# Moving three stick-breaking head pairs into the value projection, and a 512-column form of three output projections

### What is the reference?

```python
def sb_mixer(h, w_in, w_out):
    q, k, v = jnp.split(h @ w_in, 3, axis=-1)
    q, k, v = heads(q), heads(k), heads(v)          # 16 heads of 64
    def block(args):                                # 128 queries at a time
        idx, q_blk = args
        z = jnp.einsum('bhtd,bhsd->bhts', q_blk, k).astype(jnp.float32) * scale
        mask = s_pos[None, :] < t_pos[:, None]
        sp = jnp.where(mask, jax.nn.softplus(z), 0.0)
        rem = lax.cumsum(sp, axis=3, reverse=True) - sp
        weights = jnp.where(mask, jnp.exp(jax.nn.log_sigmoid(z) - rem), 0.0)
        return jnp.einsum('bhts,bhsd->bhtd', weights.astype(v.dtype), v)
    return o @ w_out

# elsewhere: y = gla_mixer(...) ends in o @ w_out, the hybrid layer in mix @ w_out,
# and each result is added to the residual x.  The state-space branch (S5) needs
# tables of cos/sin of n*theta for its 2048 states.
```

### Which lines change?

Pairs 1 and 2 of the heads get their products, softplus and sums in the value projection, as pair 0 had; pair 1 its exponential and bound too. The value halves accumulate in banks 6, 7 and 2, 3. The loop behind the projection starts at pair 3 and does the outputs of pairs 0 and 1 in its first turn. S5 steps on VectorE are left out beside the first four tiles and the last three, and what remains is done around the softplus results of pairs 0 and 1; eight of the sixteen S5 angle rows stay beside the value packets, eight go to ScalarE in turns 4 to 7 of the loop. In `add_projection` the two matmuls with the high weights become one over both halves of the activations (2 x 256 columns into one whole bank), and VectorE adds the second half of the bank in an instruction of its own.

```diff
-S5_ANGLES_FROM, S5_ANGLES_EACH = 17, 3
+S5_ANGLES_AT = {18: (0, 3), 22: (3, 6), 23: (6, 8)}
...
+def mm_both(k, pe, n, bank, arrives=None, leaves=None):
+    hi, lo = (p.rearrange("p (c m) -> p c m", c=DC) for p in parts_of(k, n))
+    halves = k.ps[:, bank, :].rearrange("p (a t) -> p a t", a=2)
+    for c in range(DC):
+        if arrives is not None:
+            pe.wait_ge(arrives[0], arrives[1] + c + 1)
+        pe.matmul(halves, hi[:, c, :], k.xs[:, :, c, 0:SEQ], start=(c == 0), stop=False, skip_group_check=True)
+        last = pe.matmul(k.ps[:, bank, 0:SEQ], lo[:, c, :], k.xs[:, 0, c, 0:SEQ], start=False, stop=(c == DC - 1),
+                         skip_group_check=True)
+        if leaves is not None and c < DC - 1:
+            last.then_inc(leaves, 1)
+    return last
...
-            mm_packet(k, pe, packet + n, tile(n), arrives=arrives, leaves=k.xs_free if n == 7 else None
-                      ).then_inc(k.tile_done, 1)
+            mm_both(k, pe, packet + n, bank[n], arrives, k.xs_free if n == 7 else None).then_inc(k.tile_done, 1)
...
         def add(n):
             dve.wait_ge(k.tile_done, packet + n + 1)
+            k.dve(dve.tensor_tensor(k.x[:, n, META:TOK], k.ps[:, bank[n], SEQ:2 * SEQ], k.x[:, n, META:TOK], ALU.add))
+            k.dve.settle(dve)
             dve.tensor_tensor(tile(n), tile(n), k.x[:, n, META:TOK], ALU.add).then_inc(k.dve_emptied, 1)
...
+    v_bank = ((6, 7), (2, 3))
...
-            if n == 15:
-                softplus(0)
-            if n == 19:
-                weights(0)
-            elif n >= S5_ANGLES_FROM:
-                first = S5_ANGLES_EACH * (n - S5_ANGLES_FROM - (n > 19))
-                s5_angles(k, act, first, first + S5_ANGLES_EACH)
-        for p in range(1, PAIRS + 1):
+            if n in (15, 16, 21):
+                softplus({15: 0, 16: 1, 21: 2}[n])
+            elif n in (19, 20):
+                weights(n - 19)
+            elif n in S5_ANGLES_AT:
+                s5_angles(k, act, *S5_ANGLES_AT[n])
+        for p in range(3, PAIRS + 1):
...
-            if p > 1:
-                weights(p - 1)
+            weights(p - 1)
+            if 4 <= p < 8:
+                s5_angles(k, act, 2 * p, 2 * p + 2)
...
+            if n == 8:
+                turned_dve(k, dve, cq)
...
-            beside(S5_BESIDE)
+            if 4 <= n < 13:
+                beside(S5_BESIDE)
...
-        turned_dve(k, dve, cq)
         kept(0)
+        beside(2 * S5_BESIDE)
+        kept(1)
+        beside(10 ** 9)
         for half in range(2):
...
             if half == 0:
                 bounded(0)
-            beside(5 * S5_BESIDE)
-        beside(10 ** 9)
+                bounded(1)
+            if half == 0:
+                kept(2)
...
-        for p in range(1, PAIRS + 2):
+        for p in range(3, PAIRS + 2):
...
-            if p >= 2:
-                dve.wait_ge(k.sb_av, 2 * (p - 1))
-                split(k, dve, p - 2, ps[:, 6 + p % 2, 0:SEQ]).then_inc(k.mix_ready, 1)
-            for _, step in tables[p - 1:p]:
+            for g in (0, 1) if p == 3 else (p - 2,):
+                dve.wait_ge(k.sb_av, 2 * (g + 1))
+                split(k, dve, g, ps[:, 6 + g % 2, 0:SEQ]).then_inc(k.mix_ready, 1)
+            for _, step in tables[0:2] if p == 3 else tables[p - 2:p - 1]:
...
         tiles.wait_emptied(pe, 8)
         products(0)
-        for half in range(2):
...
-            if half == 0:
-                sums(0)
+        tiles.wait_emptied(pe, 13)
+        products(1)
+        values(0, 0, 4)
+        sums(0)
+        sums(1)
+        values(1, 0, 2)
+        products(2)
+        values(1, 2, 4)
+        sums(2)
         tiles.wait_emptied(pe, 19)
-        for p in range(1, PAIRS + 2):
+        for p in range(3, PAIRS + 2):
             if p < PAIRS:
                 products(p)
-            if 2 <= p <= PAIRS:
+            if p == 3:
+                outputs(0)
+            elif p <= PAIRS:
                 sums(p - 1)
-            if p >= 2:
-                outputs(p - 2)
+            outputs(p - 2)
```

More of the change, by code:

```diff
@@ L932, in add_projection, with wide_packets @@
     k.x_mode, k.late = "projected", packet + 7
-def wide_packets(k, pe, n0, banks, free):
-    for j in range(4):
+def wide_packets(k, pe, n0, banks, free, lo=0, hi=4):
+    for j in range(lo, hi):
         if j == 0:
@@ L1402, in _ @@
             for t in range(2):
-                dve.tensor_scalar(vt[:, t, half * 512:(half + 1) * 512], ps[:, 2 * half + t, :], k.rcol[:, t:t + 1],
+                dve.tensor_scalar(vt[:, t, half * 512:(half + 1) * 512], ps[:, v_bank[half][t], :], k.rcol[:, t:t + 1],
                                   None, ALU.mult).then_inc(k.dve_emptied, 1)
@@ L1411, in _ @@
                           gains[:, GAIN["norm1"] * DC:(GAIN["norm1"] + 1) * DC], ALU.mult).then_inc(k.gains_made, 1)
-        for p in range(1, PAIRS + 2):
+        for p in range(3, PAIRS + 2):
             if p < PAIRS:
                 kept(p)
-            if 2 <= p <= PAIRS:
+            if p <= PAIRS:
                 bounded(p - 1)
-            if p >= 2:
-                dve.wait_ge(k.sb_av, 2 * (p - 1))
-                split(k, dve, p - 2, ps[:, 6 + p % 2, 0:SEQ]).then_inc(k.mix_ready, 1)
-            for _, step in tables[p - 1:p]:
+            for g in (0, 1) if p == 3 else (p - 2,):
+                dve.wait_ge(k.sb_av, 2 * (g + 1))
+                split(k, dve, g, ps[:, 6 + g % 2, 0:SEQ]).then_inc(k.mix_ready, 1)
+            for _, step in tables[0:2] if p == 3 else tables[p - 2:p - 1]:
                 step()
@@ L1466, in outputs, with values, free @@
                           ).then_inc(k.sb_av, 1)
+        def values(half, lo, hi):
+            def free():
+                tiles.wait_emptied(pe, 15)
+            wide_packets(k, pe, p0 + 16 + 4 * half, v_bank[half], free, lo, hi)
         tiles.wait_emptied(pe, 8)
         products(0)
-        for half in range(2):
[L1471 to L1474, removed]
-            if half == 0:
-                sums(0)
+        tiles.wait_emptied(pe, 13)
[7 more added lines that the diff above has]
+        sums(2)
         tiles.wait_emptied(pe, 19)
-        for p in range(1, PAIRS + 2):
+        for p in range(3, PAIRS + 2):
             if p < PAIRS:
                 products(p)
-            if 2 <= p <= PAIRS:
+            if p == 3:
+                outputs(0)
+            elif p <= PAIRS:
                 sums(p - 1)
-            if p >= 2:
-                outputs(p - 2)
+            outputs(p - 2)
     k.mixes += DC
```

### Where does the old version spend its time?

One profiled execution on the slowest core, in us unless ns is written; L12 is line 12 of the kernel. 1 busy time (PEld: TensorE's weight loads), 2 busy tenths in 40 slices (PEclk: granted clock), 3 DMA queues, 4 the chain that ended last, 5 costly groups with the idle time before them and its releaser, 6 DMA issues.

```text
span 1953.0 us, 29595 instructions
## 1 busy us (share of the span) xinstructions
PE 1811.7 (93%) x10037; PEld 1377.8 (71%) x10040; DVE 1147.1 (59%) x2460; ACT 953.4 (49%) x1765; POOL 1223.0 (63%) x708
## 2 busy tenths in 40 slices
PE   8999999999999998899999999999999877777787
PEld 7999889999999987799998878974444322222222
DVE  5444554444544476654457775566667666677664
ACT  5444656444644456654448444554444444444443
POOL 8888666888788877288887962534443443343431
PEclk9999999999999999999999999999999999999999
DMA  7555444655565655156664441499999999999996
GB/s 265 187 186 186 151 152 130 194 184 189 174 190 187 185 162 171 42 185 188 187 185 135 123 152 48 151 354 421 421 421 421 421 421 411 422 420 422 421 410 288
DMA packets 98267, 486.36 MB, mean 249 GB/s; under 512 B 11888, under 2 KB 12912, under 8 KB 65152
## 3 DMA queue, kind: packets, MB, share of 16 engines
q1 hardware_dynamic: 60304, 213.20, 34.6%
q0 software_dynamic: 36864, 268.45, 33.2%
q10 hardware_dynamic: 1008, 3.54, 0.5%
HBM read 484.10 MB, written 1.05 MB: 248 GB/s over the span
## 4 chain that ended last, share of the span: by engine, by line
PE 70%; DMA 15%; ACT 7%; DVE 5%; issue 2%; POOL 1%; DVEq 0%; ACTq 0%; POOLq 0%
PE ps L810 16%; DMA arena<-uv_tab,arena 15%; PE ps L2566 10%; PE ps L177 10%; PE ps L179 9%; PE ps L178 9%; PE ps L808 7%; PE ps L2511 1%; ACT arena L2440 1%; DVE arena L2747 1%; PE ps L813 1%; POOL arena L2617 1%; PE ps L1735 1%; ACT L2432 1%; ACT split L211 0%
## 5 line engine op out<-in xcount | busy, mean ns | idle before, releaser
L536 POOL TENSOR_TENSOR split<-raw,split 128x1024 fp32r<-128x1024 f32 x358 | 858.1, 2404 | 305.2 <-ACT split L211 299.9
L211 ACT ACTIVATE split<-raw 128x1024 fp32r<-128x1024 f32 x382 | 404.7, 1063 | 502.8 <-PE ps L179 292.3
L2566 PE MATMUL ps<-arena 128*128 128x512 f32 x1024 | 495.8, 617 | 104.4 <-ACT arena L2440 103.5
L2617 POOL DMA_INDIRECT arena<-uv_tab,arena x256 | 268.2, 1048 | 388.4 <-PE ps L2566 353.3
L810 PE MATMUL ps<-xs,split 128*128 128x512 f32 x1344 | 470.5, 393 | 0.0
L2566 PEld LDWEIGHTS ps<-arena 128*128 128x128 f32 x1024 | 181.1, 191 | 406.4 <-ACT arena L2440 253.9
L808 PE MATMUL ps<-xs,split 128*128 128x256 f32 x1176 | 328.5, 279 | 0.0
L810 PEld LDWEIGHTS ps<-xs,split 128*128 128x128 f32 x1344 | 247.0, 188 | 43.5
L177 PE MATMUL ps<-xs,split 128*128 128x256 f32 (+1 forms) x800 | 229.3, 287 | 5.1 <-DVE arena L1376 2.1
L808 PEld LDWEIGHTS ps<-xs,split 128*128 128x128 f32 x1176 | 221.1, 188 | 6.9
L178 PE MATMUL ps<-xs,split 128*128 128x256 f32 (+1 forms) x800 | 225.5, 282 | 0.0
(11 more groups left out here) (413 smaller groups left out, 2610.8 us busy)
## 6 DMA issues: line engine op xcount, KB each, us to landing
raw<-wstream SPq DMA_DIRECT2D x393, 512.0 KB, 3.6
over_split<-wstream SPq DMA_DIRECT2D x8, 512.0 KB, 7.5
arena<-uv_tab,arena POOLq DMA_INDIRECT x256
arena<-small SPq DMA_DIRECT2D x1, 1195.0 KB
arena<-xT SPq DMA_DIRECT2D x1, 1024.0 KB, 6.6
arena<-keys ACTq DMA_DIRECT2D x1, 1024.0 KB, 6.7
arena<-rows ACTq DMA_DIRECT2D x1, 512.0 KB, 4.3
over_h<-wstream SPq DMA_DIRECT2D x1, 512.0 KB, 8.7
```

Of the source, the lines that this page charges most:

```text
L211: act.activation(parts_of(k, m)[0], raw_slot(k, m), ACT.Copy).then_inc(k.hi_done, 1)
L536: pool.tensor_tensor(lo, raw_slot(k, n), hi.bitcast(F32), ALU.subtract).then_inc(k.lo_done, 1)
L2566: last = pe.matmul(ps[:, banks[t][0] + i, :], diag[:, n % 4, :], ring[n % NS][:, D + i * 512:D + (i + 1) * 512], start=False, stop=ends, s ...
L2617: pool.indirect_dma_start(ring[n % NS], None, ins["uv_tab"], bass.IndirectOffsetOnAxis(ap=ids[:, b, s:s + 1], axis=0)).then_inc(k.px_in[n ...
```

### How long did it take before?

| | before |
|---|---|
| median of 3 runs | 1954.33 us (1954.24 to 1954.7) |
| profiled execution | 1954.75 us, span 1953.0 us |
| PE busy | 1811.7 us (93%) |
| DVE busy | 1147.1 us (59%) |
| ACT busy | 953.4 us (49%) |
| POOL busy | 1223.0 us (63%) |
| share of the chain that ended last | PE 70%, DMA 15%, ACT 7%, DVE 5%, issue 2%, POOL 1% |

### Did it help?

Faster: a run takes 0.53% less time than it did.

The changed kernel takes 1944.28 us (median of 6 runs, 1943.5 to 1945.89) against 1954.62 us before (median of 6, 1954.24 to 1956.31): a ratio of 0.9947, 95% interval 0.9937 to 0.9956, or 10.3 us (8.6 to 12.3). The profiled execution took 1945.37 us, its span 1943.5 us.

A forecast was written before the change was run, and what follows sets the result against it. TensorE was taken to bound the stages around the loop, a chain of products, softplus, exponential, products the loop itself. Terms -9.9 - 1.5 - 1.9 + 5.8 + 1.0 = -6.5 us gave 1947.8 us, range 1944.8 to 1951.2.

The forecast's parts named there:

- the waits at the first tiles: First four query tiles: without S5 steps beside them, most of the 2.1 us wait for their eviction goes; -1.9 us.
- the cost of the moved work: Value projection: products and sums of pairs 1 and 2 cost their full TensorE time, 2 x 2.9 = 5.8 us.
- the output projections: Three output projections: 512-column matmuls save at best 0.5 us each, the second addition delays about as much; counted zero.
- Dropping two turns: Loop over head pairs: starting at pair 3 drops 9.9 us; later turns stay at 4.4 us.
- a wait of 1.5 us: Value projection: the wait for the last value eviction is covered by the sums of pair 2; -1.5 us.
- VectorE's fuller first turn: First turn of the loop: VectorE gets two splits and two table steps more; +1.0 us allowed.
- The gain lasts to the end: Behind the loop: TensorE holds everything there, so the gain should last to the end of the kernel.
- The way to a slower kernel: Five remaining turns 1 us longer each, value projection stalled 6 us by late weight copies: +4.5 us; slower given 0.03.

### Why was the prediction wrong?

The prediction said 1947.8 us, between 1944.8 and 1951.2; the kernel took 1944.28 us. The direction held and so did the mechanism in the main; the size did not: 6.5 us of gain were forecast, 10.3 us measured (8.6 to 12.3). What failed is the sum. Three of its terms gave too small a gain: the waits at the first tiles (-1.9 us, measured -2.6), the cost of the moved work (+5.8 us, measured +5.3) and the output projections (0, measured -0.7). Together they are 2.0 us of the missing 3.8. The other 1.8 us stood in no term, and no run locates them.

**The main cause.** Two turns of a loop in which TensorE waits were moved to a place where it does not. The products of pairs 1 and 2 left the loop, and with them the 9.95 us between pair 1's and pair 3's products, during which TensorE's records covered 6.10 us and its clock was at half for part of the time (0.83 on average). In the value projection the same work costs its bare length, 5.3 us. This pays only together with the second part of the change, which keeps the small S5 table steps of VectorE (fillers put between its evictions, the copies that free TensorE's result banks) away from the first four and the last three tiles of queries and keys. From the norm ahead of the stage to the feed-forward stage behind its output projection the changed kernel is 8.2 us shorter, and with the old output projections put back it still is 7.9 us shorter and takes 1945.23 us. These 7.9 us are made up of 2.6 us by which pair 0's products start earlier, less 3.8 us by which the value projection grew, and 9.0 us by which the loop shrank.

**Dropping two turns, -9.9 us: right.** The loop from its start to pair 7's products went from 27.62 to 18.65 us, 9.0 us less; the difference to 9.9 is the late turn told below. Of the 9.95 us some 3.4 were at half clock, in which executions differ: in a second execution of the kernel before the same stretch took 10.63 us.

**The cost of the moved work, +5.8 us: too high by 0.5.** The prediction took a turn's 3.76 us of busy TensorE of the loop and subtracted 0.9 for the outputs, for each of two pairs. But a busy time in a sparse stretch is not the time the work takes in a dense one: a record of 0.28 us stands where starts are 0.12 us apart, and each short burst in the loop ends with such a tail. In the dense stream of the changed kernel the products of pairs 0 and 1 run from 744.60 to 746.20 us and their sums from 757.46 to 760.89 us, by their starts, or 1.6 + 3.4 = 5.0 us for two pairs. Pair 2 stands alone and costs more (its products take 0.86 us to the next matmul, its sums 1.9 us). As a whole the value projection grew by 30.49 - 26.68 = 3.8 us while a wait of 1.5 us in it went, so the two moved pairs cost 5.3 us there; the prediction made the growth 4.3.

**VectorE's fuller first turn, +1.0 us: right, with some luck.** The first turn of the shortened loop gives VectorE two splits (writing the attention outputs as high and low parts) and two table steps more. With the old projections put back the loop has one turn of 5.39 us at full clock, behind a stretch in which VectorE does this work without a pause and takes a softplus result 1.5 us after it was ready. In the changed kernel's own trace the long turn (5.40 us) is one turn earlier, its granted clock is 0.68, and the chain goes through TensorE's sums at half clock; VectorE's lateness is hidden behind that. Either delay costs 1.0 us, and they did not add up.

**The waits at the first tiles, -1.9 us: too low by 0.7, and the spacing misread.** Without S5 steps beside the first four query tiles, pair 0's products start 2.6 us earlier, counted from the norm ahead of the stage, and with nothing but the spacing changed the kernel before took 1951.6 us against 1953.63. That, however, is the smaller part of it. With the S5 steps put back behind all evictions, the otherwise changed kernel took 1952.38 us: the spacing is worth 8.1 us there, against 1944.28 us. The prediction treated moved pairs and moved steps as two gains to be added. Its sum did not suffer from that, as the change makes both moves, but the pairs need the spacing. Pair 1's logits take the banks that the first values had, and as the changed code is written the first values then wait for the last key tile's eviction; with S5 steps in front of it that cost 3.1 us, and TensorE's clock was at half for the next 2.9 us. The stick-breaking stage became 1.6 us shorter by the spacing alone (in a trace that lost 1.1 us to a longer stretch at half clock), about 0.9 us by the pairs without the spacing (1.2 with 0.3 of it from the projection), and 7.9 us by both together.

**The output projections, 0 us: wrong by 0.7.** The prediction let the second addition take back all that the merged matmuls save, 0.5 us a projection by an estimate for which it showed no row. The kernel before with the new projections alone gains 0.20, 0.28 and 0.23 us across the three in its trace. In the second one of the changed kernel, eight packets take 22.45 us from their first matmul to the next one behind them, against 22.83 us with three matmuls a block. That is 0.38 us for 64 merged pairs, or 6 ns a pair; of it 0.28 us arrive, so the second addition takes back 0.1. The Trainium skill's page "TensorE: Matmul & The Clock Gate", section "Back-to-back issue gap", gives N/2.4 + 2.5 ns from one start to the next for a matmul of N columns taken by itself at the full clock; by that one matmul in place of two saves 2.5 ns, an estimated 0.16 us a projection. The trace does not agree: it shows 0.38 us.

**The gain lasts to the end: right.** Behind the stage the changed kernel's lead, taken packet by packet, stays at 8.0 us up to the retrieval stage, to within 0.1 us; the third projection makes it 8.2.

**The way to a slower kernel, an end near 1959 us: it did not occur.** It had VectorE's table steps and ScalarE's angle rows add 1 us to each of five turns, and late weight copies of ScalarE stall the value projection by 6 us. The eight angle rows that were moved into the loop fit where ScalarE stands idle: the turns of 4.42 us have them, and turns without took as long. No run moves these rows alone. The weights' high parts were never late: no wait of TensorE for a packet shows in the value projection. A danger of this kind was real elsewhere: with S5 steps in front of VectorE's last evictions the value projection did stall, by 3.1 us.

**What stays open.** Added up, the corrected terms are -9.95 + 5.3 - 1.5 + 1.0 - 2.6 = -7.8 us for the stage, where 7.9 were measured with the old projections, and -0.7 for the projections: -8.5 us, or about 1946.1 us. That is 0.1 us short of the smallest gain in the interval and still inside the stated range; what took the time out of the range are the other 1.8 us to the median, which are not located. Between the two shown executions 1.3 us come from a late copy of ScalarE at the start of the retrieval stage, which a second execution of the kernel before did not have; the first feed-forward packets are 1.0 us earlier, and with a stretch at half clock in the gated linear attention 1.4 us are lost again. The level of the kernel before moves as well: 19 and 13 later executions of it had medians of 1953.91 and 1953.63 us, against the 1954.62 us that the result is measured from. The new projections alone gained 2.5 us (1.0 to 4.7) in the kernel before, where their places in the trace show 0.7, so part of this may go with where instructions lie rather than with what they do; no run separates that from the spread between executions.

### What carries over to other kernels?

Price work that moves from a waiting loop into a dense stream by the distance between starts in a dense stretch, not by busy time in the sparse one; here that gave 5.0 to 5.3 us in place of 5.8. When work is moved ahead of a stage, list which buffers it now holds and which release the stage then waits for: here what VectorE did in front of its evictions decided whether the stage became 8 us shorter or 1. Small fillers on an engine that also frees buffers belong where the next eviction is not due, and a filler and a move that look like two gains may be one.

### What did the runs show of the hardware?

In one output projection, at a granted clock of 1.00, one matmul over 512 columns in place of two over 256 with the same weights saved 6 ns (22.45 against 22.83 us for 64 of them). How long TensorE's granted clock was half differed without any change in the work in front of it: at the loop's head the kernel before had 3.4 us of it in one execution (779.05 to 782.45 us, mean granted clock 0.50) and 6.8 us in the next (778.90 to 785.70 us, 0.50), and its stage was 1.1 us longer the second time. The changed kernel with the old projections had none there. ScalarE stood idle for 2.53 us ahead of its first copy of the key scores in one execution and for 1.25 us in the six others, a difference of 1.3 us that no row explains.
